# Two slots of the first and third down projections by seven products, in another order of slots

## The chip, the cores and the metric

One Trainium2 chip, of which the kernel uses one core. The metric is the device time of one execution in microseconds (us). Engines: TensorE (PE) multiplies, VectorE (DVE), ScalarE (ACT) and GpSimd (POOL) do the elementwise work, SyncE (SP) issues the loads.

## The reference

Two layers over 256 tokens of 1024 channels in float32. Each layer is

```
x = x + 0.5 * swiglu(rmsnorm(x, norm_ffn1), ffn1_w_in, ffn1_w_out)
z = rmsnorm(x, norm_mix) @ mix_w_in          # 512 + 512 + 512 columns
y = [rmsnorm(s5_group(z[:, :512])), rmsnorm(gmlp_group(z[:, 512:]))]
x = x + y @ mix_w_out
x = x + 0.5 * swiglu(rmsnorm(x, norm_ffn2), ffn2_w_in, ffn2_w_out)
```

with `swiglu(h) = (silu(h @ w_g) * (h @ w_u)) @ w_out`, 2816 hidden channels, and a final rmsnorm. `s5_group` is a diagonal complex state-space recurrence; its transition tables (powers of a complex number per state, and small matrices made from them) depend on the weights alone and are computed in the kernel. Four feed-forward blocks therefore exist, two in a layer; the text calls their down projections (`@ w_out`) the first to the fourth. The first and third belong to `ffn1`, the second and fourth to `ffn2`.

## The kernel before, in words

**Products.** Every float32 product is made of three matmuls of 128 x 512 (function `three`, L508): each operand is split into a high part (float32r) and the rest (`w_hi`, `w_lo`; `h_hi`, `h_lo`), and hi*hi, hi*lo and lo*hi are added in PSUM. ACT makes the high part (a copy, L1024) and DVE the rest (a subtraction, L1338).

**Down projections.** 22 rows (blocks of 128 hidden channels) come in 11 slots of two. In a plain slot each of the two rows has four outputs (two halves of the columns by two halves of the tokens), so 24 matmuls. In a slot by seven products (`seven_rows`) the 2 x 2 blocks of a slot are multiplied in Strassen's manner (Winograd's form): 7 products, so 21 matmuls. It needs sums of the weight blocks (`sums_make`: four subtractions on DVE in a second copy of the slot's weights, which SP loads into an area of its own by `load_sums`; `sums_split`: one copy on ACT and one subtraction on DVE, 2048 wide, for their high and low parts), sums of the activation blocks (`hidden_hi`, `hidden_lo`, `sums_hi`, `sums_lo`), and after the last such slot of a stage a fold of four product banks into the residual `x` (`first_product` on ACT, `fold` on DVE, eight instructions). Before the change slots 2 to 8 of the second and fourth down projections go this way, and no slot of the first and third.

**Order.** Each engine walks the same list of half-steps `h`: 44 for the up projection, then one per row of the down projection. DVE and ACT do at step `h` what is listed for it in this order: the gate, the split of row `h`, the sums' split, the hidden tile's high and low parts, the sums. The split of row n (`split`) waits until row n-4 is done on PE, since the split weights lie in a ring of four halves (`RING`); the raw weights lie in three buffers of two rows (`RAW`), and SP waits for a free one before it loads.

**What else runs in the first and third down projections.** PE turns the last three hidden tiles after row 1 (L614), then the spatial weights (`prep_ws`). Two groups of table transposes (`prep_groups`, L724 and L731) stand after the rows in `GROUPS_AT`, and ACT copies them out three steps later. POOL works through the tables from the beginning of the layer on (`prep_first`, `prep_rest`): the powers for four steps (`bp`, instructions of 256 elements), then `make_tables`, which doubles the cosine and sine tables from 1 to 64 columns (16 to 512 elements), then the diagonal skip weights are added to `m_sb`. Only then does it come to `mix`: the norm of the mixing stage (L1684, `rstd_c`), which ACT needs to copy out the first block of the input projection (`zs`, L1208). DVE transposes that into `u_blk` (L1524), and PE waits for it (`u_done`) with the products that feed the recurrence (L841).

Of the kernel before, what the change touches and what calls it, by code (L numbers as in the profile page):

```python
# [18 lines left out]
FT = FF // P  # L19
# [27 lines left out]
GROUPS_AT = (11, 16)  # L47
# [17 lines left out]
def last_half(p, b):  # L65
# [4 lines left out]


SEVEN = (2, 3, 4, 5, 6, 7, 8)
N7 = len(SEVEN)

AREA = (0, 1, 0, 1, 4, 2, 3)
LOAD_AT = (26, 28, 36, 38, 40, 4 * UB + 8, 4 * UB + 10)
SUMS_AT = ((25, 25), (29, 29), (36, 36), (41, 41), (4 * UB + 3, 4 * UB + 3), (4 * UB + 5, 4 * UB + 6),
           (4 * UB + 9, 4 * UB + 11))
SPLIT_AT = (28, 31, 4 * UB + 9, 4 * UB + 11, 4 * UB + 13, 4 * UB + 15, 4 * UB + 17)

TAIL_AT, TAIL = 4 * UB + 5, (8, 9, 10)
FOLD_AT = 4 * UB + 2 * SEVEN[-1] + 5
# [18 lines left out]
def seven_of(h):  # L101

    slot = (h - DN2) // 2
    return SEVEN.index(slot) if h >= DN2 and slot in SEVEN else None
# [37 lines left out]
def build(nc, a, out):  # L142
    stack = ExitStack()
    with stack:
# [29 lines left out]
        with ExitStack() as first_use:  # L174
            cw = first_use.enter_context(nc.sbuf_tensor("cw", [P, 2, NQ, T + 1, 2, CH], F32))
            eb = first_use.enter_context(nc.sbuf_tensor("eb", [P, NQ, 2, P], F32))
# [33 lines left out]
        hs_end = sb("hs_end", [P, 2, 512], F32R)  # L210
        hid = sb("hid", [P, 4, 2, 256])
# [91 lines left out]
        def hs_hi_of(i):  # L303
            return hs_hi[:, i, :] if i < 5 else hs_hi_last[:, :] if i == 5 else hs_end[:, 0, :]

        def hs_lo_of(i):
            return hs_lo[:, i, :] if i < 6 else hs_end[:, 1, :]

        def sums_full(m):

            i = m % N7
            uses = [q for q in range(N7) if AREA[q] == AREA[i]]
            return s_full[AREA[i]], ((m // N7) * len(uses) + uses.index(i) + 1) * 32
# [26 lines left out]
        def _(sp):  # L340
# [42 lines left out]
            def load_sums(l, h):  # L383

                for i in range(N7):
                    if LOAD_AT[i] == h:
                        m = l * N7 + i
                        if i == 0:
                            sp.wait_ge(half_done, half(l, UP2) + 1)
                        if i in (2, 3):  # L390
                            sp.wait_ge(slo_done, m - 1)
                        if i > 4:
                            sp.wait_ge(half_done, half(l, DN2))
                        k = 2 * SEVEN[i]
                        src = a["ffn2_w_out"][l, k * P:(k + 2) * P, :].rearrange("(t p) m -> p t m", p=P)
                        dst = areas[AREA[i]].rearrange("p (t c m) -> p t c m", t=2, c=2)
                        for c in range(2):
                            sp.dma_start(dst[:, :, 1 - c, :], src[:, :, c * 512:c * 512 + 512]).then_inc(s_full[AREA[i]], 16)

            def load_ffn(l, j):  # L400
# [5 lines left out]
                for b in range(2 if p == 0 else 0, UB):  # L406
                    for kk in range(2):
                        load_up(l, j, w_in, b, kk)
                        if j:
                            load_sums(l, 4 * b + 2 * kk)  # L410
# [12 lines left out]
                for k in range(0, FT, 2):  # L423
                    if j:
                        load_sums(l, 4 * UB + k)
                    if j and k // 2 in SEVEN:
                        load_seven(l, (DNS[j] + k) // 2, w_out, k)
                    else:
                        load_rows(l, (DNS[j] + k) // 2, w_out, k)
                if p == 2 * DEPTH - 1:  # L430
                    sp.wait_ge(slo_done, l * N7 + AREA.index(4) + 1)
# [73 lines left out]
        def _(pe):  # L505
# [137 lines left out]
            def end_rows(l, h, pairs):  # L643
# [11 lines left out]
                pe.wait_ge(p1_done, l + 1)  # L655
# [81 lines left out]
            def seven_rows(l, i, h, k, pairs, extra):  # L737


                s, n = half(l, h) % RING, (l * N7 + i) % 2  # L740
# [7 lines left out]
                for q in range(4):  # L748
                    a_hi.append(hs_hi_of(i)[:, q * P:q * P + P])
                    a_lo.append(hs_lo_of(i)[:, q * P:q * P + P])  # L750
# [8 lines left out]
                def summed(b):  # L759
                    w = slice(b * 512, b * 512 + 512)  # L760
                    return s_hi[:, n, w], s_lo[:, n, w]

                first, last = i == 0, i == N7 - 1
                m = l * N7 + i
# [12 lines left out]
            def ffn(l, j):  # L777
# [11 lines left out]
                for k in range(FT - (END_ROWS if end else 2)):  # L789
                    h = DNS[j] + k  # L790
                    if j and k // 2 in SEVEN:
                        if k % 2 == 0:
                            i = SEVEN.index(k // 2)
                            pe.wait_ge(hlo_done, UB * f + UB)
                            pe.wait_ge(salo_done, l * N7 + i + 1)
                            seven_rows(l, i, h, k, pairs, (bank[2 * c0], bank[2 * c0 + 1], bank[2 * t0], bank[2 * t0 + 1]))
                        continue
                    pe.wait_ge(hlo_done, UB * f + k // 2 + 1)
                    pe.wait_ge(lo_done, half(l, h) + 1)
                    rows_half(half(l, h) % RING, h_hi[:, k, :], h_lo[:, k, :], pairs, k == 0, False).then_inc(half_done, 1)  # L800
                    if k == 1:
                        for b in range(8, UB):
                            hidden_turn(l, j, b)
# [187 lines left out]
        def _(act):  # L991
            A = nc.scalar.activation

            def sums_split(l, h):

                for i in range(N7):
                    if SPLIT_AT[i] == h:
                        m = l * N7 + i
                        act.wait_ge(sb_done, 4 * m + 4)
                        if m > 1:  # L1000
                            act.wait_ge(seven_done, m - 1)
                        A(s_hi[:, m % 2, :], areas[AREA[i]], ACT.Copy).then_inc(shi_done, 1)
# [87 lines left out]
            def hidden_hi(l, j, b):  # L1090
                act.wait_ge(hT_done, UB * (2 * l + j) + b + 1)
                if j and b in SEVEN:
                    m = l * N7 + SEVEN.index(b)
                    act.wait_ge(sa_done, 3 * m)
                    A(a21[:, 0, :], hidden_bank(l, j, b)[:, P:2 * P], ACT.Copy)
                    A(a21[:, 1, :], hidden_bank(l, j, b)[:, P:2 * P], ACT.Copy, scale=-1.0).then_inc(a21_done, 1)
# [3 lines left out]
            def sums_hi(l, b):  # L1100
                m = l * N7 + SEVEN.index(b)
                act.wait_ge(sa_done, 3 * m + 3)
                if m % N7 == 6:
                    act.wait_ge(hid_done, 2 * UB * (2 * l + 2))
                A(hs_hi_of(m % N7), sums_a.rearrange("p i m -> p (i m)"), ACT.Copy).then_inc(sahi_done, 1)

            def first_product(l, j):

                act.wait_ge(seven_done, l * N7 + N7)
                A(sums_b[:, 0, 0:512], bank[2 * ROLES[l, "ffn2"][0]][:, :], ACT.Copy, scale=0.5).then_inc(p1_done, 1)  # L1110
# [44 lines left out]
            def ffn(l, j):  # L1155
# [6 lines left out]
                for h in range(4 if f else 5, 4 * UB + FT + 2):  # L1162
# [3 lines left out]
                    if j:  # L1166
                        sums_split(l, h)
                    if j and h < TAIL_AT and h - 1 in HIDDEN_AT and HIDDEN_AT.index(h - 1) in SEVEN:
                        sums_hi(l, HIDDEN_AT.index(h - 1))
                    if j and h == TAIL_AT:  # L1170
                        for b in TAIL:
                            hidden_hi(l, j, b)
                        sums_hi(l, TAIL[0])
                    elif h in HIDDEN_AT and not (j and h > TAIL_AT):
                        hidden_hi(l, j, HIDDEN_AT.index(h))
                    if j and h == FOLD_AT:
# [143 lines left out]
        def _(dve):  # L1320
# [20 lines left out]
            def sums_make(l, h):  # L1341

                for i in range(N7):
                    m = l * N7 + i
                    q = areas[AREA[i]].rearrange("p (i m) -> p i m", i=4)
                    if SUMS_AT[i][0] == h:
                        dve.wait_ge(*sums_full(m))
# [3 lines left out]
                    if SUMS_AT[i][1] == h:  # L1351
# [5 lines left out]
            def sums_split(l, h):  # L1357

                for i in range(N7):
                    if SPLIT_AT[i] == h:  # L1360
                        m = l * N7 + i
                        dve.wait_ge(shi_done, m + 1)
                        TT(s_lo[:, m % 2, :], areas[AREA[i]], s_hi[:, m % 2, :].bitcast(F32), ALU.subtract).then_inc(slo_done, 1)
# [20 lines left out]
            def norm_in(l, i, h, acc, scales, last_half):  # L1384

                pairs = ROLES[l, stage_of(i)]
                before = l - 1 if i == 0 else l
                if acc == ACC_FFN2:
                    dve.wait_ge(fold_done, 8 * before + 8)
# [56 lines left out]
            def hidden_lo(l, j, b):  # L1446
                if j and b in SEVEN:
                    m = l * N7 + SEVEN.index(b)
# [5 lines left out]
                    TT(sums_a[:, 0:2, :], tiles[:, 0:4:3, :], a21[:, :, :], ALU.subtract).then_inc(sa_done, 1)  # L1454
                    dve.wait_ge(sa_done, 3 * m + 1)
                    TT(sums_a[:, S2, :], sums_a[:, S1, :], tiles[:, 0, :], ALU.subtract).then_inc(sa_done, 1)
                    dve.wait_ge(sa_done, 3 * m + 2)
                    TT(sums_a[:, S4, :], tiles[:, 2, :], sums_a[:, S2, :], ALU.subtract).then_inc(sa_done, 1)
# [5 lines left out]
            def sums_lo(l, b):  # L1464
                m = l * N7 + SEVEN.index(b)
                dve.wait_ge(sahi_done, m + 1)
                TT(hs_lo_of(m % N7), sums_a.rearrange("p i m -> p (i m)"), hs_hi_of(m % N7).bitcast(F32),
                   ALU.subtract).then_inc(salo_done, 1)

            def fold(l, j):  # L1470


                c0, c1, t0, t1_ = ROLES[l, "ffn2"]
                p5, p6, p7 = bank[2 * c0 + 1], bank[2 * t0], bank[2 * t0 + 1]
                p1, u2, u3 = (sums_b[:, 0, i * 512:i * 512 + 512] for i in range(3))
                xb = [[x[:, t, c * 512:c * 512 + 512] for c in range(2)] for t in range(2)]
                n = 8 * l
                dve.wait_ge(p1_done, l + 1)
# [11 lines left out]
            def ffn(l, j):  # L1490
# [7 lines left out]
                for h in range(4 if f else 5, 4 * UB + FT + 1):  # L1498
# [3 lines left out]
                    if j:  # L1502
                        sums_split(l, h)
# [446 lines left out]
```

## Time and profile before

| | us |
|---|---|
| median of 3 runs | 905.18 (905.13 to 905.24) |
| profiled execution | 905.17 |
| its span, first to last instruction | 903.4 |
| PE busy | 895.7 (99%) |
| DVE busy | 631.3 (70%) |
| ACT busy | 512.3 (57%) |
| POOL busy | 372.2 (41%) |

The two stages that the change touches are the first down projection, at 134.0 to 198.4 us of the span, and the third, at 579.0 to 643.2 us. A busy share over the whole span says little of a stage: POOL works mainly in the two `ffn1` blocks and hardly in the `ffn2` blocks.

### The profile page before, as it was taken

What the parts mean: (1) busy time and instruction counts of PE and PEld (TensorE: products, weight loads), DVE (VectorE), ACT (ScalarE), POOL (GpSimd) and SP (SyncE); (2) the same over time, 40 slices, a digit from 0 to 9 for tenths busy, and PEclk for the clock granted to TensorE, in tenths of its full rate; (3) what the DMA queues carried; (4) which work ended last, traced back from release to release, by engine and by line L of the source; (5) the groups of instructions that cost most, each with busy time, mean ns of one, the idle gap of its engine ahead of it and who ended that gap; (6) DMA issues with size and microseconds to landing.
All of it is one profiled execution on the core that took longest, in us unless ns stands there. A gap on an engine that the chain in (4) does not pass through costs nothing.

```text
span 903.4 us, 12906 instructions
## 1 busy us (share of the span) xinstructions
PE 895.7 (99%) x4929; PEld 742.3 (82%) x4929; DVE 631.3 (70%) x745; ACT 512.3 (57%) x747; POOL 372.2 (41%) x574
## 2 busy tenths in 40 slices
PE   9999999999999999999999999999999999999997
PEld 7888888888888888888888888888888888888886
DVE  4555565448976569889865656643888855889897
ACT  6544454458767465656464445444686654656474
POOL 3488999894510000000055889988735100000000
PEclk9999999999999999999999999999999999999999
DMA  9786555554256677875658665555344466786661
GB/s 277 205 267 188 187 186 164 173 176 141 95 186 195 198 247 222 302 237 177 203 170 251 188 188 188 186 186 179 114 176 137 145 206 194 252 279 234 236 218 47
DMA packets 139759, 176.18 MB, mean 195 GB/s; under 512 B 18857, under 2 KB 110129, under 8 KB 139697
## 3 DMA queue, kind: packets, MB, share of 16 engines
q1 hardware_dynamic: 139408, 174.82, 60.5%
q8 instruction: 39, 0.64, 0.3%
q10 hardware_dynamic: 288, 0.53, 0.2%
q14 instruction: 24, 0.19, 0.1%
HBM read 174.28 MB, written 1.05 MB: 194 GB/s over the span
## 4 chain that ended last, share of the span: by engine, by line
PE 99%; DVE 0%; ACT 0%; issue 0%; POOL 0%; POOLq 0%; ACTq 0%
PE bank L509 30%; PE bank L511 30%; PE bank L510 30%; PE bank L614 2%; PE bank L519 1%; PE bank L841 1%; PE bank L869 0%; PE bank L859 0%; PE bank L974 0%; PE bank L882 0%; PE bank L724 0%; PE bank L945 0%; PE bank L731 0%; PE bank L547 0%; PE bank L897 0%; PE bank L564 0%
## 5 line engine op out<-in xcount | busy, mean ns | idle before, releaser
L1338 DVE TENSOR_TENSOR w_lo<-raw,w_hi 128x1024 fp32r<-128x1024 f32 x274 | 345.9, 1272 | 207.9 <-ACT w_hi L1024 207.7
L1024 ACT ACTIVATE w_hi<-raw 128x1024 fp32r<-128x1024 f32 x274 | 288.4, 1061 | 230.7 <-PE bank L511 213.7
L509 PE MATMUL bank<-w_hi,x_hi 128*128 128x512 f32 x856 | 336.7, 393 | 0.0
L511 PE MATMUL bank<-w_hi,x_lo 128*128 128x512 f32 x856 | 333.5, 390 | 0.0
L510 PE MATMUL bank<-w_lo,x_hi 128*128 128x512 f32 x856 | 333.2, 389 | 0.0
L509 PEld LDWEIGHTS bank<-w_hi,x_hi 128*128 128x128 f32 x856 | 160.7, 188 | 35.5 <-issue 2.5
L511 PEld LDWEIGHTS bank<-w_hi,x_lo 128*128 128x128 f32 x856 | 160.6, 188 | 33.9
L510 PEld LDWEIGHTS bank<-w_lo,x_hi 128*128 128x128 f32 x856 | 160.8, 188 | 32.3
L1684 POOL TENSOR_TENSOR rstd_c<-ms_c,neg_half 128x2 f32<-128x2 f32 (+1 forms) x7 | 7.7, 1105 | 392.3 <-DVE ms_c L1382 392.3
L509 PE MATMUL bank<-w_hi,h_hi 128*128 128x512 f32 (+1 forms) x271 | 106.2, 392 | 0.0
L511 PE MATMUL bank<-w_hi,h_lo 128*128 128x512 f32 (+1 forms) x271 | 105.0, 387 | 0.0
L510 PE MATMUL bank<-w_lo,h_hi 128*128 128x512 f32 (+1 forms) x271 | 104.9, 387 | 0.0
L1087 ACT ACTIVATE sil<-bank,rstd_c 128x256 f32<-128x256 f32 x88 | 36.8, 470 | 55.0 <-PE bank L511 55.0
L1675 POOL TENSOR_TENSOR sc<-sc 128x16 f32<-128x16 f32 (+1 forms) x154 | 61.2, 398 | 12.3
L511 PEld LDWEIGHTS bank<-w_hi,h_lo 128*128 128x128 f32 x271 | 50.9, 188 | 10.5
L509 PEld LDWEIGHTS bank<-w_hi,h_hi 128*128 128x128 f32 x271 | 50.9, 188 | 10.4
L510 PEld LDWEIGHTS bank<-w_lo,h_hi 128*128 128x128 f32 x271 | 50.9, 188 | 10.0
L1675 POOL TENSOR_TENSOR pt<-sc,bp 128x256 f32<-128x256 f32 x56 | 54.6, 974 | 4.4
L1443 DVE SCALAR_TENSOR_TENSOR hid<-bank,rstd_c,sil 128x256 f32<-128x256 f32 x88 | 38.5, 479 | 25.3 <-ACT sil L1087 25.3
L1678 POOL TENSOR_SCALAR sc<-sc 128x16 f32<-128x16 f32 (+1 forms) x90 | 33.3, 370 | 7.7
L1675 POOL TENSOR_TENSOR bp<-pt 128x256 f32<-128x256 f32 x32 | 33.5, 1047 | 2.5
L1031 ACT ACTIVATE x_hi<-bank,gains 128x256 fp32r<-128x256 f32 x48 | 18.9, 475 | 18.9 <-PE bank L519 18.4
(251 smaller groups left out, 933.1 us busy)
## 6 DMA issues: line engine op xcount, KB each, us to landing
raw<-in_ffn_w_in SPq DMA_DIRECT2D x172, 512.0 KB
raw<-in_ffn_w_out SPq DMA_DIRECT2D x30, 1024.0 KB
raw<-in_mix_w_in SPq DMA_DIRECT2D x12, 1024.0 KB
raw<-in_mix_w_out SPq DMA_DIRECT2D x8, 1024.0 KB
sums_b<-in_ffn_w_out SPq DMA_DIRECT2D x16, 512.0 KB, 6.9
raw<-in_ffn_w_out SPq DMA_DIRECT2D x14, 512.0 KB
area<-in_ffn_w_out SPq DMA_DIRECT2D x8, 512.0 KB, 6.7
raw<-in_ffn_w_out SPq DMA_DIRECT2D x14, 256.0 KB
```

The costliest lines, as they stand in the source:

```text
L509: mm(o, hi_a, hi_b, start=first, stop=False)
L510: mm(o, hi_a, lo_b, start=False, stop=False)
L511: return mm(o, lo_a, hi_b, start=False, stop=last)
L519: ins = nc.tensor.transpose(turned(pair, j)[:, h * P:h * P + P], x[:, h, k * P:k * P + P], ident[:, :])
L614: ins = nc.tensor.transpose(hidden_bank(l, j, b)[:, c:c + P], hid[:, b % 4, h, ft * P:ft * P + P], ident[:, :])
L1024: A(w_hi[:, n % RING, :], raw[:, s, (n % 2) * 1024:(n % 2) * 1024 + 1024], ACT.Copy).then_inc(hi_done, 1)
L1031: A(x_hi[:, k, :], turned(pair, j), ACT.Copy, scale=gain_of(l, i, k)).then_inc(xhi_done, 1)
L1087: A(sil[:, b % 2, t, :], bank[2 * pair + t][:, 0:256], ACT.Silu, scale=rstd_c[:, t:t + 1]).then_inc(sil_done, 1)
L1338: TT(w_lo[:, n % RING, :], raw[:, s, (n % 2) * 1024:(n % 2) * 1024 + 1024], w_hi[:, n % RING, :].bitcast(F32), ALU.subtract).then_inc(lo_d ...
L1443: STT(hid[:, b % 4, t, :], bank[2 * pair + t][:, 256:512], rstd_c[:, t:t + 1], sil[:, b % 2, t, :], ALU.mult, ALU.mult).then_inc(hid_done, 1)
L1675: link(nc.gpsimd.tensor_tensor(o, x0, x1, op))
L1678: link(nc.gpsimd.tensor_scalar(o, x0, s1, s2, op0, op1))
```

## The change

- Slots 4 and 5 of the first and third down projections go by seven products; they take hidden tiles 8 and 9, and the order of the tiles over the slots is 0, 1, 2, 3, 8, 9, 4, 5, 6, 7, 10.
- Their weight sums lie in areas 2 and 3 (the place of `x_hi` and `x_lo`), loaded at step 4*UB+8 and 4*UB+10 of SP's list once the up projection is done; they are made at steps 4*UB+5 and 4*UB+8 and split at 4*UB+7 and 4*UB+11. The split sums of the first lie over `eb`, those of the second over `x_hi`, `x_lo`; the activations' sums lie over `hid`, their scratch over `sil`.
- A fold stands in these stages too, at step 4*UB+15.
- The first group of table transposes moves from row 11 to row 13 and waits for five instructions of the fold.
- POOL adds the skip weights after the mixing stage's norm and after two memsets, not before the norm.

```diff
-GROUPS_AT = (11, 16)
+GROUPS_AT = (13, 16)
+ORDER = ((0, 1, 2, 3, 8, 9, 4, 5, 6, 7, 10), tuple(range(UB)))
-SEVEN = (2, 3, 4, 5, 6, 7, 8)
+SEVEN = ((4, 5), (2, 3, 4, 5, 6, 7, 8))
+AREA = ((2, 3), (0, 1, 0, 1, 4, 2, 3))
+LOAD_AT = ((4 * UB + 8, 4 * UB + 10), (26, 28, 36, 38, 40, 4 * UB + 8, 4 * UB + 10))
+SUMS_AT = (((4 * UB + 5, 4 * UB + 5), (4 * UB + 8, 4 * UB + 8)),
...
+SPLIT_AT = ((4 * UB + 7, 4 * UB + 11), (28, 31, 4 * UB + 9, 4 * UB + 11, 4 * UB + 13, 4 * UB + 15, 4 * UB + 17))
+FOLD_AT = tuple(4 * UB + 2 * slots[-1] + 5 for slots in SEVEN)
...
+                        if AREA[j][i] in (2, 3):
+                            sp.wait_ge(half_done, half(l, DNS[j]))
...
                         if m == 0:
-                            pe.wait_ge(hlo_done, UB * f + UB)
+                            pe.wait_ge(fold_done, 8 * f + 5)
...
+                if acc == ACC_FFN1:
+                    dve.wait_ge(fold_done, 8 * (2 * before + 1))
...
                 nc.gpsimd.memset(h_im[:, :, 0:1], 0.0).then_inc(ku_done, 1)
+                pool.wait_ge(ku_done, l + 1)
+                prep_tail(l)
```

`prep_tail` is the two POOL instructions that stood at the end of `prep_rest`, with their waits.

## Rows read from the trace of the kernel before

**Rows 1.** Page: busy time by engine; shares of the chain that ended last

```profile
PE 895.7 (99%) x4929; PEld 742.3 (82%) x4929; DVE 631.3 (70%) x745; ACT 512.3 (57%) x747; POOL 372.2 (41%) x574
PE 99%; DVE 0%; ACT 0%; issue 0%; POOL 0%; POOLq 0%; ACTq 0%
```

**Rows 2.** Stretch of the first down projection: length, busy time of each engine

```profile
134.00:198.40 64.40, 64.40 (x361) 53.36 (x360) 30.65 (x29) 30.91 (x41) 56.77 (x100) 1.00 0.51 173
```

**Rows 3.** PE timeline: start, duration, instruction; rows 0, 1, 2, recurrence's products

```profile
134.02 0.39 PE L509 MATMUL bank<-w_hi,h_hi 128*128 128x512 f32 x1
...
139.24 0.40 PE L511 MATMUL bank<-w_hi,h_lo 128*128 128x512 f32 x1
...
141.14 0.47 PE L509 MATMUL bank<-w_hi,h_hi 128*128 128x512 f32 x1
...
215.26 2.95 PE L841 MATMUL bank<-u_blk,eb 128*64 128x64 f32 x93
```

**Rows 4.** DVE groups by form: busy us, mean ns, idle before

```profile
L1333 DVE TENSOR_TENSOR w_lo<-raw,w_hi 128x1536 fp32r<-128x1536 f32 x14 | 24.5, 1753 | 3.3 <-ACT w_hi L1015 3.3
L1363 DVE TENSOR_TENSOR s_lo<-area,s_hi 128x2048 fp32r<-128x2048 f32 x4 | 9.2, 2293 | 1.6 <-ACT s_hi L1002 1.6
L1454 DVE TENSOR_TENSOR sc<-bank,a 128x256 f32<-128x256 f32 x14 | 5.9, 422 | 1.1 <-DVE hs_lo L1467 0.5
L1348 DVE TENSOR_TENSOR area<-area 128x512 f32<-128x512 f32 x4 | 2.7, 684 | 0.0
```

**Rows 5.** DVE timeline of the second down projection: first and last of the fold

```profile
442.51 0.68 DVE L1479 SCALAR_TENSOR_TENSOR sums_b<-bank,sums_b 128x512 f32<-128x512 f32 x1
...
446.83 0.69 DVE L1488 TENSOR_TENSOR x<-x,sums_b 128x512 f32<-128x512 f32 x1
```

**Rows 6.** DVE timeline of the first down projection: splits of rows 5, 6

```profile
140.76 1.26 DVE L1338 TENSOR_TENSOR w_lo<-raw,w_hi 128x1024 fp32r<-128x1024 f32 x1 [1.12 <-ACT w_hi L1024]
...
145.34 1.23 DVE L1338 TENSOR_TENSOR w_lo<-raw,w_hi 128x1024 fp32r<-128x1024 f32 x1 [2.71 <-ACT w_hi L1024]
```

**Rows 7.** POOL timeline, first layer: powers, end of tables, the norm

```profile
144.09 1.32 POOL L1675 TENSOR_TENSOR pt<-sc,bp 128x256 f32<-128x256 f32 x2
145.49 1.68 POOL L1675 TENSOR_TENSOR bp<-pt 128x256 f32<-128x256 f32 x1
...
155.67 0.73 POOL L1675 TENSOR_TENSOR bp<-pt 128x256 f32<-128x256 f32 x1
...
203.44 0.13 POOL L1848 MEMSET decay<- 128x16 f32 x1
...
207.98 1.62 POOL L1684 TENSOR_TENSOR rstd_c<-ms_c,neg_half 128x2 f32<-128x2 f32 x1 [1.23 <-DVE ms_c L1382]
```

**Rows 8.** POOL timeline, second layer: end of powers, 512-element instructions, tables' end

```profile
597.41 0.74 POOL L1675 TENSOR_TENSOR bp<-pt 128x256 f32<-128x256 f32 x1
...
635.43 1.92 POOL L1675 TENSOR_TENSOR pt<-sc,sinn 128x512 f32<-128x512 f32 x1
637.42 2.14 POOL L1675 TENSOR_TENSOR cosn<-pt 128x512 f32<-128x512 f32 x1
...
646.07 0.13 POOL L1848 MEMSET decay<- 128x16 f32 x1
```

**Rows 9.** DVE timeline, second layer: three splits back to back

```profile
634.69 5.96 DVE L1338 TENSOR_TENSOR w_lo<-raw,w_hi 128x1024 fp32r<-128x1024 f32 x3 [6.29 <-ACT w_hi L1024]
```

**Rows 10.** ACT timeline: split of row 9; `zs` of both layers

```profile
152.34 1.06 ACT L1024 ACTIVATE w_hi<-raw 128x1024 fp32r<-128x1024 f32 x1 [1.12 <-PE bank L511]
...
212.71 1.57 ACT L1208 ACTIVATE t<-bank,rstd_c 128x256 f32<-128x256 f32 x4 [1.66 <-PE bank L511]
...
657.54 1.57 ACT L1208 ACTIVATE t<-bank,rstd_c 128x256 f32<-128x256 f32 x4 [1.38 <-PE bank L511]
```

**Rows 11.** Areas of the sums: time from issue to landing

```profile
DMA to landing us min/median/max: 4.6/6.7/7.9
```

More of the change, by code:

```diff
@@ L101, in seven_of, with seven_no, seven_tile @@
 def seven_of(h):
-    slot = (h - DN2) // 2
-    return SEVEN.index(slot) if h >= DN2 and slot in SEVEN else None
+    for j in range(2):
+        if DNS[j] <= h < DNS[j] + FT and (h - DNS[j]) // 2 in SEVEN[j]:
+            return SEVEN[j].index((h - DNS[j]) // 2)
+    return None
+def seven_no(l, j, i):
+    return l * (N7[0] + N7[1]) + j * N7[0] + i
+def seven_tile(j, b):
+    slot = ORDER[j].index(b)
+    return SEVEN[j].index(slot) if slot in SEVEN[j] else None
 def residuals(l, a):
@@ L210, in build @@
         hs_end = sb("hs_end", [P, 2, 512], F32R)
+        with ExitStack() as second_use:
+            hs_first = second_use.enter_context(nc.sbuf_tensor("hs_first", [P, 4, 512], F32R))
         hid = sb("hid", [P, 4, 2, 256])
@@ L301, in gain_out_of, with hs_hi_of, hs_lo_of, s_of @@
             return gains[:, g:g + 1]
-        def hs_hi_of(i):
+        def hs_hi_of(j, i):
+            if j == 0:
+                return hs_first[:, 2 * i, :]
             return hs_hi[:, i, :] if i < 5 else hs_hi_last[:, :] if i == 5 else hs_end[:, 0, :]
-        def hs_lo_of(i):
+        def hs_lo_of(j, i):
+            if j == 0:
+                return hs_first[:, 2 * i + 1, :]
             return hs_lo[:, i, :] if i < 6 else hs_end[:, 1, :]
[L309 to L313, printed above, removed]
+        def s_of(j, i):
+            if j:
+                return s_hi[:, i % 2, :], s_lo[:, i % 2, :]
+            if i == 0:
+                return e_hi[:, :], e_lo[:, :]
+            return x_hi[:].rearrange("p k c -> p (k c)"), x_lo[:].rearrange("p k c -> p (k c)")
+        def sums_scratch(j):
+            if j:
+                return sums_a, a21[:, :, :]
+            flat = sil[:].rearrange("p a t m -> p (a t m)")
+            return (flat[:, 0:4 * P].rearrange("p (i m) -> p i m", i=4),
+                    flat[:, 4 * P:6 * P].rearrange("p (i m) -> p i m", i=2))
+        def fold_area(j):
+            return areas[0] if j else areas[2]
+        def sums_full(l, j, i):
+            t = AREA[j][i]
+            before = l * (AREA[0] + AREA[1]).count(t) + (AREA[0].count(t) if j else 0)
+            return s_full[t], (before + AREA[j][:i + 1].count(t)) * 32
         def turned(pair, k):
@@ L760, in summed @@
                     w = slice(b * 512, b * 512 + 512)
-                    return s_hi[:, n, w], s_lo[:, n, w]
-                first, last = i == 0, i == N7 - 1
-                m = l * N7 + i
+                    return t_hi[:, w], t_lo[:, w]
+                first, last = i == 0, i == N7[j] - 1
+                m = seven_no(l, j, i)
                 c11, c12, c21 = bank[2 * pairs[0]], bank[2 * pairs[1]], bank[2 * pairs[0] + 1]
@@ L992, in _, with sums_split @@
             A = nc.scalar.activation
[L994 to L998, printed above, removed]
+            def sums_split(l, j, h):
+                for i in range(N7[j]):
+                    if SPLIT_AT[j][i] == h:
+                        m = seven_no(l, j, i)
                         act.wait_ge(sb_done, 4 * m + 4)
-                        if m > 1:
+                        if j and i > 1:
                             act.wait_ge(seven_done, m - 1)
-                        A(s_hi[:, m % 2, :], areas[AREA[i]], ACT.Copy).then_inc(shi_done, 1)
+                        if j == 0 and i == 0 and l:
+                            act.wait_ge(e_done, 2 * l)
+                        if j == 0 and i == 1:
+                            act.wait_ge(slo_done, m)
+                        A(s_of(j, i)[0], areas[AREA[j][i]], ACT.Copy).then_inc(shi_done, 1)
             def split(l, h):
@@ L1165, in ffn @@
                     split(l, UPS[j] + h)
[L1166 to L1169, printed above, removed]
+                    sums_split(l, j, h)
+                    if not (j and h >= TAIL_AT):
+                        if h - 1 in HIDDEN_AT and seven_tile(j, HIDDEN_AT.index(h - 1)) is not None:
+                            sums_hi(l, j, HIDDEN_AT.index(h - 1))
+                        if h in HIDDEN_AT:
+                            hidden_hi(l, j, HIDDEN_AT.index(h))
                     if j and h == TAIL_AT:
@@ L1172, in ffn @@
                             hidden_hi(l, j, b)
[L1173 to L1176, printed above, removed]
+                        sums_hi(l, j, TAIL[0])
+                    if h == FOLD_AT[j]:
                         first_product(l, j)
@@ L1339, in split, with sums_make @@
                    w_hi[:, n % RING, :].bitcast(F32), ALU.subtract).then_inc(lo_done, 1)
[L1341 to L1347, printed above, removed]
+            def sums_make(l, j, h):
+                for i in range(N7[j]):
+                    m = seven_no(l, j, i)
+                    q = areas[AREA[j][i]].rearrange("p (i m) -> p i m", i=4)
+                    if SUMS_AT[j][i][0] == h:
+                        dve.wait_ge(*sums_full(l, j, i))
                         TT(q[:, T1, :], q[:, 0, :], q[:, T1, :], ALU.subtract).then_inc(sb_done, 1)
@@ L1355, in sums_make, with sums_split @@
                         TT(q[:, T4, :], q[:, 3, :], q[:, T2, :], ALU.subtract).then_inc(sb_done, 1)
[L1357 to L1363, printed above, removed]
+            def sums_split(l, j, h):
+                for i in range(N7[j]):
+                    if SPLIT_AT[j][i] == h:
+                        t_hi, t_lo = s_of(j, i)
+                        dve.wait_ge(shi_done, seven_no(l, j, i) + 1)
+                        TT(t_lo, areas[AREA[j][i]], t_hi.bitcast(F32), ALU.subtract).then_inc(slo_done, 1)
             def residual(l, acc, pair, last_half, c, t, scale):
@@ L1446, in hidden_lo @@
             def hidden_lo(l, j, b):
-                if j and b in SEVEN:
-                    m = l * N7 + SEVEN.index(b)
+                if seven_tile(j, b) is not None:
+                    m = seven_no(l, j, seven_tile(j, b))
+                    s_a, a_21 = sums_scratch(j)
                     tiles = hidden_bank(l, j, b)[:, :].rearrange("p (i m) -> p i m", i=4)
@@ L1851, in prep_rest, with prep_tail @@
                 make_tables(1, NC)
+            def prep_tail(p):
                 pool.wait_ge(tables_done, p + 1)
```

151 lines of the change are left out of this document (77 added, 74 removed).

## The prediction

> **What bounds the kernel now.** I read the page first: PE is busy for 895.7 us of a span of 903.4, and 99% of the chain that ended last is PE [rows 1]. Whatever takes matmuls away shortens the kernel, as long as nobody comes late for PE. So the second view is the stretch of the first down projection: in 64.4 us PE is busy throughout, DVE 30.65 us and ACT 30.91 us, but POOL 56.77 us, 88% [rows 2]. POOL is off the chain, yet it is nearly full here, and that is where the change puts its work. The third view is the timeline of each engine in this stretch and in the mixing stage behind it: who is late first if DVE gets more to do. The profiled execution took 905.17 us, its span 903.4 and 1.8 around it, and the median is 905.18, so differences in the span can be put on the median as they are.
>
> **What is removed on PE.** In rows 0 and 1 the first and the 24th matmul start at 134.02 and 139.24 [rows 3]: 5.22 over 23 steps is 0.227 us for a matmul. A slot by seven products has 21 in place of 24, so it saves 3 x 0.227 = 0.68; four slots save 2.72 us, 1.36 in each of the two stages. The order of slots costs nothing by itself, since all tiles but 8, 9 and 10 are ready long before.
>
> **What DVE gets.** For each stage: sums of the weights, 2 x 4 subtractions of 0.68; their low parts, 2 x 2.29; three small subtractions for each of two tiles (0.42 for the 256 wide one, I take 0.29 for each of the 128 wide ones, as two thirds of it); two low parts of 512 elements at 0.68; the fold, 4.9 to 5.0 us for eight [rows 4, 5]. It loses four splits of 1.23 and gets two of 1.75 [rows 4, 6]. That is 5.5 + 4.6 + 2.0 + 1.4 + 5.0 - 1.4 = 17 us on top of 30.65, so DVE would be busy for 48 of 63 us. That fits on average. The order decides.
>
> **How DVE and POOL stand to each other.** POOL's `bp` instruction takes 0.73 at 155.67 and 1.68 at 145.49; during the second DVE runs the split at 145.34 to 146.57, and POOL ends 0.60 after it [rows 6, 7]. In the other direction three splits back to back take 5.96 us at 634.69 in place of 3 x 1.2, while POOL's instructions beside them take 1.92 and 2.14 [rows 8, 9]. The two alternate: a DVE instruction of length d with two operands in SBUF waits for POOL's instruction of length p, runs, then POOL's next one runs. The round takes d + p - 0.29: with d 1.23 and p 1.05 or 1.28, DVE's three splits come out at 5.95 from this, and 5.96 was measured. So back to back DVE loses p - 0.19 for each such instruction (0.43 to 0.55 beside POOL's 256-element ones of 0.62 and 0.74 [rows 7], 0.05 beside the shortest) and POOL loses d - 0.37 for each (0.86 for a split).
>
> The Trainium skill, SBUF — State Buffer, section "SBUF: two separate sides", says that DVE and GpSimd share a port pair under an exclusive lock, which a DVE instruction with two SBUF inputs takes for its whole length. The trace agrees in the lengths just named. By that rule the instructions that read a bank of PSUM and one SBUF operand (half of the fold, the tiles' sums) take no lock; if they did, POOL would lose some 1.2 us more in each layer and the time would be about 2 us later than the forecast.
>
> **Walk through DVE's queue, first layer.** Times are of the trace before, since nothing moves until 134. The load for the first sums is issued at 134.0 and lands by 142.9 if it takes the longest 7.9 after two issues [rows 11]; DVE comes to it later, so it costs nothing. The split of row 5 ends at 142.02 [rows 6], the hidden tile with its sums 143.6. POOL has 12 instructions of 256 elements left at 144 (its `bp` of 155.67 is the last of them [rows 7]), so every locked DVE instruction alternates with one. Four weight sums to 147.7; split of row 6 to 149.3; low part to 150.3; tile 9 (PSUM, no lock) to 151.9; split of row 7 to 153.4 (PE needs it at 154.8); the first sums' 2048-wide low part to 156.1; low part to 157.2; tile 10 to 157.7; the split of slot 4, 1.75, to 159.4. PE starts row 2 at 141.14 [rows 3] and would finish row 7 six rows of 2.72 later, at 157.5. It waits 2.0 us for slot 4. Without POOL the same list ends at 156.4 and there is 1.1 of slack. ACT is no reason: it splits slot 4 when row 5 is done at 152.1 (the same signal released it at 152.34 before [rows 10]).
>
> After that POOL's instructions are short. The second sums end at 162.7, the split of slot 5 at 164.4 (needed at 164.3), ACT's high part of the second sums 164.6, DVE's low part 166.9, needed after nine products' matmuls at 166.4. That is another 0.5. Slot 5 ends at 169.7. DVE splits rows 12 to 15 to 171.3 and begins the fold, whose fifth instruction ends at 174.5; PE reaches the table transposes at 175.15, so the new wait for the fold is covered by 0.6 us. Behind it on PE stand the transposes and rows 14 on, whose weights are split; if the fold came a microsecond later it would cost 0.4. The second group of transposes, three rows behind the first in place of five, finds the banks copied out: ACT needs 2.8 us for that and PE's three rows take 8.2. Sum of PE's waits in this stage: 2.5 us.
>
> **What POOL loses.** Locked instructions added in a stage: eight of 0.69 (0.32 each, 2.6), two of 2.29 (3.8), two low parts (0.6), four of the fold (1.3), two splits of 1.75 in place of four of 1.23 (-0.7): together 7.6 us. The tables ended at 203.57 [rows 7]. They would end at 211.2, but by then the mixing stage's splits fall beside them, which before came when POOL was done; four of them cost 0.86 each, so 214.6. Then the norm, 1.62 [rows 7], ends at 216.2. The skip weights no longer stand ahead of it: POOL was busy with them until 206.75 (the norm's idle 1.23 begins there), so their move saves 3.2 here, already in the sum; behind the memsets they end near 219.8, and ACT comes to `m_sb` about then, so at that place I cost them at nothing (0 to 0.5).
>
> ACT needs the norm for `zs`, which began at 212.71 when PE released it [rows 10]. It would now begin at 216.2, 3.5 later, less 0.1 of signal time: the products of the recurrence, at 215.26 before [rows 3], start near 218.7. In the first layer it is therefore POOL that sets the time, +3.4 us, whether or not PE waited in the down projection: 1.36 saved, 2.5 lost there and 2.3 at `u_done`, all within one account.
>
> **Second layer.** POOL begins its tables on PE's signal, so it moves with PE, and it stands better: its last 256-element instruction ended at 598.15 with the turns at 584.5, in the first layer at 156.40 with the turns at 139.5, 3 us closer [rows 7, 8]. By the same walk the 256-element ones run out three DVE instructions earlier, slot 4 waits 1.5 and slot 5 0.4: 1.9 lost, 1.36 saved. The tables ended at 646.2 [rows 8]; plus 7.6 and 3.0 for splits beside them, 656.8, and the norm at 658.4, where `zs` began at 657.54 [rows 10]: +0.9. That is a little more than +0.5, so POOL sets it again, by 0.9.
>
> **Sum.** 3.4 + 0.9 = +4.3: 905.2 + 4.3 = 909.5 us. The bounds: DVE's and POOL's losses from nothing (then -2.72) to 1.5 times the estimate of 7.6 in both layers (+7.6, to 917), of which I hold a third either way likely: 907 to 912. The least certain row is the alternation beside 256-element instructions, since the trace shows it back to back only beside those of 512. SP's queue: the two new loads stand ahead of the split slots' loads and their wait for row 0 is over before the next buffer is free at 137.3, so nothing queues. Traffic grows by 3 MB at half a share of the DMA engines [rows 2]: nothing.
>
> **Rivals.**
> - *All is hidden.* DVE keeps ahead of PE, and POOL's delay stays inside the room it has: `zs` at 211.35 needs the tables by 209.7, so up to 6.1 us of delay, splits beside them included. For it: DVE is busy for only half of the stage and no PE wait is seen there. Against it: 7.6 counted. The time: 905.2 - 2.7 = 902.5.
> - *Only DVE is late.* POOL loses less than that, but PE waits in the down projections: -2.72 + 2.5 + 1.9 = +1.7, 906.9; with half of these waits 904.7. For it: the walk has a slack of 1.1 only.
> - *The fold's wait decides.* If DVE is over 0.6 late at row 13, PE stands there with all banks, and what ACT copies out moves: 1 to 2 us more in each stage, on top of the second rival: 909 to 911, or on the first: 905. I count it inside the forecast's range.
> - *The change doesn't do what it says*: that slots aren't 21 matmuls. The counts are in the code; under 0.01.
>
> **How the numbers follow.** POOL sets the time (907 to 912.5): 0.52. Only DVE late (904.5 to 907.2): 0.22. All hidden (902.3 to 904): 0.21. More than 912.5: 0.05. A change under 0.2% (1.8 us) can't be told from none: faster is below 903.4, which is most of the third case, 0.19; slower is above 907.0, all of the first and last and a little of the second, 0.60; the rest, 0.21, is the same. The range of 8 in 10 reaches from 902.4 to 912.3; the likeliest case's own is 907 to 912.
>
> **What would show it.** In the changed profile: 12 matmuls fewer; an idle time of PE before the first matmul of slot 4 ended by DVE's `w_lo` of L1333's form, about 2.0 and 1.5 us, and about 0.5 in slot 5 ended by `s_lo`; DVE's weight sums at 1.1 to 1.3 us each in the first stage in place of 0.69; the last `decay` memset of POOL near 214.5, and PE waiting for `u_blk` by 2 to 3 us in the first layer and under 1 in the second. No wait before the table transposes. The prediction is wrong if POOL's tables end before 210, or if PE's waits in the two stages sum to less than 1 us.

## Result and the profile after

The changed kernel takes 909.87 us (median of 6 runs, 909.68 to 910.96) beside 905.21 (904.87 to 905.46) for the kernel before: ratio 1.0053 [1.0042, 1.0064], slower by 4.66 us. The profiled execution took 909.68 us, its span is 908.0. Times are medians; one execution of experiment 1, at 994.3 us and a granted clock of 0.851, is left out of its median (902.56 with it).

The page of the changed kernel, busy time by engine and the chain's shares, which answer to [rows 1]:

```profile
PE 895.5 (99%) x4917; PEld 741.0 (82%) x4917; DVE 671.1 (74%) x793; ACT 521.0 (57%) x761; POOL 391.9 (43%) x574
PE 26%; POOL 6%; issue 1%; DVE 1%; ACT 1%; POOLq 0%; ACTq 0%
```

Twelve matmuls are gone. PE's busy time fell by only 0.2, a first hint that some matmuls took longer. DVE has 40 us more, POOL 20 more with the same 574 instructions. The chain was all PE and now leaves it for POOL. Its shares sum to 35% because it can be followed back only to 597.94 us, in the third down projection.

The view of waits for PE (total, times, longest) has two groups that the kernel before did not have; L551 is what L509 was, L886 what L841 was:

```profile
PE bank L551 <- DVE w_lo L1388: 3.3, 2, 1.9
...
PE bank L886 <- DVE u_blk L1581: 1.3, 1, 1.3
```

The windows view of the changed kernel's first down projection, which answers to [rows 2], and of the microseconds behind PE's wait (last columns: granted clock, DMA share, GB/s):

```profile
134.10:197.60 63.50, 61.62 (x340) 50.60 (x339) 47.52 (x50) 34.57 (x48) 57.00 (x85) 0.97 0.56 190
...
160.00:161.00 1.00, 1.00 (x4) 0.75 (x4) 0.96 (x2) 0.00 (x0) 0.66 (x5) 0.59 0.72 66
161.00:162.00 1.00, 1.00 (x3) 0.76 (x3) 0.97 (x2) 0.00 (x0) 0.92 (x2) 0.50 0.66 209
162.00:163.00 1.00, 1.00 (x4) 0.76 (x3) 0.97 (x3) 0.06 (x1) 0.91 (x2) 0.50 0.98 406
```

PE timeline of the changed kernel: end of row 7, slot 4 after its wait, then the recurrence's products ([rows 3] of before), and slot 4 of the third down projection. The products of before are shown ahead of them whole, since their row in [rows 3] is of a view that ended at 218:

```profile
215.26 3.95 PE L841 MATMUL bank<-u_blk,eb 128*64 128x64 f32 x128
```

```profile
159.74 0.47 PE L551 MATMUL bank<-w_hi,h_hi 128*128 128x512 f32 x1 [1.88 <-DVE w_lo L1388]
160.05 0.49 PE L552 MATMUL bank<-w_lo,h_hi 128*128 128x512 f32 x1
...
161.19 0.63 PE L552 MATMUL bank<-w_lo,hs_first 128*128 128x512 f32 x1
161.62 0.63 PE L553 MATMUL bank<-w_hi,hs_first 128*128 128x512 f32 x1
...
219.16 3.95 PE L886 MATMUL bank<-u_blk,eb 128*64 128x64 f32 x128 [1.31 <-DVE u_blk L1581]
...
607.84 0.47 PE L551 MATMUL bank<-w_hi,h_hi 128*128 128x512 f32 x1 [1.46 <-DVE w_lo L1388]
```

DVE timeline of the changed kernel, what stands ahead of slot 4's split (compare [rows 4, 6]):

```profile
143.03 0.68 DVE L1518 TENSOR_TENSOR h_lo<-bank,h_hi 128x512 fp32r<-128x512 f32 x1
143.63 1.04 DVE L1403 TENSOR_TENSOR area<-area 128x512 f32<-128x512 f32 x1
...
146.77 1.11 DVE L1410 TENSOR_TENSOR area<-area 128x512 f32<-128x512 f32 x1
147.80 1.64 DVE L1393 TENSOR_TENSOR w_lo<-raw,w_hi 128x1024 fp32r<-128x1024 f32 x1
...
153.47 2.82 DVE L1418 TENSOR_TENSOR e_lo<-area,e_hi 128x2048 fp32r<-128x2048 f32 x1
...
157.85 1.74 DVE L1388 TENSOR_TENSOR w_lo<-raw,w_hi 128x1536 fp32r<-128x1536 f32 x1
...
161.49 0.69 DVE L1408 TENSOR_TENSOR area<-area 128x512 f32<-128x512 f32 x1
```

The four weight sums of one slot take 0.99 to 1.11 each while POOL's instructions have 256 elements, and 0.69 at 161.49, when they have 16. `h_lo`, which reads a bank, keeps its 0.68 at 143.03 beside the long ones. With POOL's table work left out (experiment 1) the first weight sum takes 0.68 at the same place in DVE's queue, and the split of slot 4 begins at 154.74 in place of 157.85:

```profile
143.93 0.68 DVE L1403 TENSOR_TENSOR area<-area 128x512 f32<-128x512 f32 x1
...
154.74 1.75 DVE L1388 TENSOR_TENSOR w_lo<-raw,w_hi 128x1536 fp32r<-128x1536 f32 x1
```

The Trainium skill (SBUF — State Buffer, section "SBUF: two separate sides") says that a DVE instruction with two SBUF inputs and a GpSimd instruction that reads SBUF take one shared port pair in turn, each for its whole length. The trace agrees: 0.68 for the one with a bank, 1.04 for the one without.

POOL timeline of the changed kernel, first and second layer, which answers to [rows 7, 8]:

```profile
157.88 2.29 POOL L1732 TENSOR_TENSOR bp<-pt 128x256 f32<-128x256 f32 x1
...
215.17 0.13 POOL L1905 MEMSET decay<- 128x16 f32 x1
215.29 1.47 POOL L1741 TENSOR_TENSOR rstd_c<-ms_c,neg_half 128x2 f32<-128x2 f32 x1
...
603.20 0.13 POOL L1889 MEMSET cosn<- 128x16 f32 x1 [0.55 <-ACT ws_raw L1178]
...
660.69 0.13 POOL L1905 MEMSET decay<- 128x16 f32 x1
660.81 1.46 POOL L1741 TENSOR_TENSOR rstd_c<-ms_c,neg_half 128x2 f32<-128x2 f32 x1
```

and ACT's `zs` of the first layer ([rows 10]), released by POOL where PE had released it:

```profile
216.79 1.57 ACT L1263 ACTIVATE t<-bank,rstd_c 128x256 f32<-128x256 f32 x4 [3.23 <-POOL rstd_c L1741]
```

The row at 603.20 is a wait that the kernel before did not have there: in the second layer POOL comes to the tables before ACT has copied the spatial weights (`ws_raw`) and stands for 0.55 us. The chain that ended last runs through it: DVE's sums of tile 9, ACT, `ws_raw`, POOL's tables, the norm, `zs`, `u_blk`.

**The account by layers.** From row 0 of the down projection to the recurrence's products: before 134.02 to 215.26, 81.24, and 81.23 in the second layer; after 134.13 to 219.16, 85.03, and 582.66 to 664.67, 82.01. That is +3.79 and +0.78, 4.57 together, against 4.51 between the two profiled executions. In the second layer PE itself comes 0.6 later to the products (the last matmul ahead of them starts 81.50 after row 0, 80.91 before), and POOL's norm adds the last 0.2. The experiments below use these intervals.

### The profile page after: what moved, and what is told of

The parts are those of the page before. It is cut to its first block and busy times, and to the rows that moved or that the text cites. A ratio compares the mean times of both kernels' runs of the same rounds, so it can differ in the third digit from the quotient of the medians.

```text
span 908.0 us, 12977 instructions
## 1 busy us (share of the span) xinstructions
PE 895.5 (99%) x4917; PEld 741.0 (82%) x4917; DVE 671.1 (74%) x793; ACT 521.0 (57%) x761; POOL 391.9 (43%) x574
## 3 DMA queue, kind: packets, MB, share of 16 engines
HBM read 177.42 MB, written 1.05 MB: 197 GB/s over the span
## 5 line engine op out<-in xcount | busy, mean ns | idle before, releaser
L1393 DVE TENSOR_TENSOR w_lo<-raw,w_hi 128x1024 fp32r<-128x1024 f32 x266 | 336.2, 1276 | 170.7 <-ACT w_hi L1073 170.5
L1073 ACT ACTIVATE w_hi<-raw 128x1024 fp32r<-128x1024 f32 x266 | 279.2, 1061 | 207.9 <-PE bank L553 190.6
L551 PE MATMUL bank<-w_hi,x_hi 128*128 128x512 f32 x856 | 336.7, 393 | 0.0
L551 PEld LDWEIGHTS bank<-w_hi,x_hi 128*128 128x128 f32 x856 | 160.7, 188 | 35.5 <-issue 2.5
L551 PE MATMUL bank<-w_hi,h_hi 128*128 128x512 f32 (+1 forms) x247 | 97.2, 394 | 3.3 <-DVE w_lo L1388 3.3
L553 PE MATMUL bank<-w_hi,h_lo 128*128 128x512 f32 (+1 forms) x247 | 96.1, 389 | 0.0
L552 PE MATMUL bank<-w_lo,h_hi 128*128 128x512 f32 (+1 forms) x247 | 95.9, 388 | 0.0
L1732 POOL TENSOR_TENSOR sc<-sc 128x16 f32<-128x16 f32 (+1 forms) x154 | 66.3, 431 | 12.3
L551 PEld LDWEIGHTS bank<-w_hi,h_hi 128*128 128x128 f32 x247 | 46.5, 188 | 13.5 <-issue 4.1
L553 PEld LDWEIGHTS bank<-w_hi,h_lo 128*128 128x128 f32 x247 | 46.5, 188 | 9.7
L1735 POOL TENSOR_SCALAR sc<-sc 128x16 f32<-128x16 f32 (+1 forms) x90 | 38.0, 422 | 7.7
L1064 ACT ACTIVATE w_hi<-raw 128x1536 fp32r<-128x1536 f32 x18 | 26.8, 1489 | 20.0 <-PE bank L553 18.9
```

The lines of the kernel that those rows point to most:

```text
L551: mm(o, hi_a, hi_b, start=first, stop=False)
L552: mm(o, hi_a, lo_b, start=False, stop=False)
L553: return mm(o, lo_a, hi_b, start=False, stop=last)
L1064: A(w_hi[:, n % RING:n % RING + 2, :].rearrange("p s m -> p (s m)")[:, 0:1536], raw[:, s, 0:1536], ACT.Copy).then_inc(hi_done, 2)
L1073: A(w_hi[:, n % RING, :], raw[:, s, (n % 2) * 1024:(n % 2) * 1024 + 1024], ACT.Copy).then_inc(hi_done, 1)
L1393: TT(w_lo[:, n % RING, :], raw[:, s, (n % 2) * 1024:(n % 2) * 1024 + 1024], w_hi[:, n % RING, :].bitcast(F32), ALU.subtract).then_inc(lo_d ...
```

## Experiments

The kernel before, timed beside them on the same chip, took 905.16 us for the first four, 905.09 for the next four, 905.0 for the last three.

**1 and 2. Without POOL's tables, on either kernel.** All POOL instructions for `bp` and the tables are replaced by memsets, so this part of the computation is left out.

```diff
-                        copy(S(0), S(24))
-                        ... (products that double the tables)
+                        link(nc.gpsimd.memset(cosn[:, :, 1:NC], 0.0))
+                        link(nc.gpsimd.memset(sinn[:, :, 1:NC], 0.0))
```

> The changed kernel; POOL's table instructions (the powers, the bp products and the doublings) are replaced by a few memsets, so what the recurrence computes is left out and the output differs. Theory (the two engines alternate on a shared resource, and POOL is late): both PE waits for slot 4 (1.9 and 1.5 us) and the wait for u_blk go, and the kernel comes out at 905.2 - 2.7 = 902.5 us. Rival (DVE has too much to do in this order by itself): the waits for slot 4 stay, and the time is 905 or more. Second rival (the fold's wait or the moved transposes cost): time above 903.5 with a PE wait at L773.

> The kernel before with the same POOL instructions replaced by memsets (same part of the computation left out). All theories: 905.2, within 0.3 us, since nothing waits for POOL there; it is the base for the run above, so that the difference of the two is the matmuls saved, 2.7 us.

Changed kernel: 902.45 us, 0.9967 [0.9958, 0.9977]; kernel before: 905.25, 0.9998 [0.9989, 1.0008]. The intervals shrink by 1.36 in each layer, and PE waits nowhere in the down projections. So the twelve matmuls are worth what they were counted at, DVE's added work alone costs nothing, and the whole loss of 7.4 us comes from DVE and POOL working at once. Taking POOL's work off the kernel before gives nothing.

**3. Changed kernel with short tables.** Only the last two doublings (the 256 and 512 element instructions of `make_tables`) are memsets, a part left out. DVE meets the same `bp` instructions ahead of slot 4; POOL is early for the norm.

```diff
-                make_tables(1, NC)
+                make_tables(1, NC // 4)
+                link(nc.gpsimd.memset(cosn[:, :, NC // 4:NC], 0.0))
+                link(nc.gpsimd.memset(sinn[:, :, NC // 4:NC], 0.0))
+                make_tables(NC, NC)
```

> The changed kernel, but the last two doublings of the cosine and sine tables (10 to 12 us of POOL) are memsets, so the tables are wrong beyond 16 columns; everything up to them is as it was, POOL is early for the norm. Theory: the waits of PE for slot 4 stay (1.9 and 1.5 us, and the half clock behind the first, 1.7 us), the wait for u_blk goes. First layer -1.36 + 1.9 + 0.4 + 1.7 = +2.6, second -1.36 + 1.5 = +0.1 to +0.5: 907.9 to 908.3 us. If POOL's late norm were the only thing that costs: 902.5. If it cost nothing: 909.9.

907.68 us, 1.0026 [1.0016, 1.0035]. Its waits of PE, and slot 4 with the window that follows:

```profile
PE bank L551 <- DVE w_lo L1388: 3.3, 2, 1.9
...
PE bank L551 <- DVE x_lo L1418: 0.2, 1, 0.2
```

```profile
161.00:162.00 1.00, 1.00 (x7) 0.81 (x5) 0.93 (x3) 0.00 (x0) 0.85 (x2) 1.00 0.94 344
```

The wait for slot 4 stands, the one for `u_blk` is gone: two separate losses. The intervals are +1.51 and +0.64. Starts of matmuls give the parts in the first layer: 2.12 at slot 4 (the listed 1.88 and a slower restart), 0.68 in slot 5, less 1.36. Of the 4.66 us, POOL's late norm thus accounts for 2.2 (909.87 - 907.68), and it hides DVE's lateness behind it in the changed kernel. The expectation was slightly too high because it kept the stretch at half clock, which did not come back in the profiled execution (907.13): seven matmuls in the microsecond, where the changed kernel had three, after a wait of the same 1.88.

**4 and 5. The moves by themselves.** Changed kernel with the skip weights back ahead of the norm; kernel before with only the two moves (table turns at 13 and 16, skip weights late).

```diff
-                pool.wait_ge(ku_done, l + 1)
-                prep_tail(l)          # back to the end of prep_rest
```

> The changed kernel with POOL's two skip-weight instructions back ahead of the norm. Theory (POOL sets the time in both layers): the norm is later by their 2.4 us plus up to one split's 0.9 in each layer, so 909.9 + 2 x (2.4 to 3.3) = 914.7 to 916.5. Rival (POOL is not what PE waits for at the recurrence): 909.9 to 911.

> The kernel before with only two parts of the change: the first group of table transposes at row 13, and the skip weights after the norm. No slot by seven products is added and the order of slots is as before. Theory: nothing, 905.2 within 0.4. Rival (the moved parts cost by themselves): 906 or more, with a PE wait at the second group of transposes or at the recurrence's second half.

917.35 us, 1.013 [1.011, 1.0149]; and 905.29, 1.0000 [0.9991, 1.0009]. Both moves together are worth nothing while POOL has room; the skip weights' alone is worth 7.5 us once it has none. The intervals are +6.57 and +3.66, so 2.8 and 2.9 beyond those of the changed kernel, where [rows 7] gave 3.2. The rest was missed by the expectation: behind a wait of 4.55 the products ran at half clock.

```profile
222.30 6.30 PE L886 MATMUL bank<-u_blk,eb 128*64 128x64 f32 x128 [4.55 <-DVE u_blk L1581]
...
673.08 3.95 PE L886 MATMUL bank<-u_blk,eb 128*64 128x64 f32 x128 [2.94 <-DVE u_blk L1581]
```

```profile
222.00:224.00 2.00, 1.70 (x32) 1.70 (x34) 1.77 (x3) 1.98 (x3) 0.00 (x0) 0.50 0.00 0
```

The first row is 2.35 longer; behind the shorter wait of the second layer the same 128 matmuls took 3.95. Slot 4 waited longer here than in the changed kernel, and its matmuls kept the full clock all the same:

```profile
160.50 0.47 PE L551 MATMUL bank<-w_hi,h_hi 128*128 128x512 f32 x1 [2.29 <-DVE w_lo L1388]
```

```profile
160.00:162.00 2.00, 1.50 (x7) 1.27 (x8) 1.97 (x3) 0.00 (x0) 1.66 (x5) 1.00 0.41 33
```

**6. One slot in place of two** (slot 4 alone in the first and third down projections).

```diff
-SEVEN = ((4, 5), (2, 3, 4, 5, 6, 7, 8))
+SEVEN = ((4,), (2, 3, 4, 5, 6, 7, 8))
```

> The changed kernel with one slot (slot 4) by seven products in the first and third down projections, not two. It saves 6 matmuls, 1.36 us. Theory: POOL loses 4.5 us in place of 7.6 in each layer, so its norm ends near 211.8 where zs could begin at 212.0, and DVE reaches the split of slot 4 about 2 us earlier, which is in time: 903.9 us (903.6 to 904.8). Rival (a fixed cost of the fold or of the new order, whatever the number of slots): 906 or more.

903.78 us, 0.9986 [0.9977, 0.9995]: half of the saving, 0.49 and 0.68 in the intervals, and no wait in the down projections. Slot 4's split begins at 155.04 in place of 157.85 (2.5 earlier after row 0), since tile 9's three sums and their low part no longer stand ahead of it; the four weight sums still do. In the first layer `zs` is still released by POOL's norm, at 212.20, which costs 0.2. The second slot turned a gain of 1.3 into a loss of 4.7.

**7 and 8. Ten POOL copies on ACT.** The copies of `cd` into `cw` between the `bp` products go to ACT at half-steps 34, 37, 39, 40 and 42, on both kernels.

```diff
-                    for g2 in range(2):
-                        ...
-                        copy(cw[...], cd[...])
+                    pool.sem_inc(gen_done, 1)
+                        if h in CW_AT:
+                            cw_copy(l, CW_AT.index(h))
```

> The changed kernel, whole, with POOL's ten copies into cw done by ACT instead, in the up projections' steps 34 to 42. POOL is relieved of some 9 us in each layer ahead of the down projection. Theory: the 256-element instructions are then over when DVE's dense stretch begins, so slot 4 is in time; the norm is about 9 us earlier than in the changed kernel, before zs can begin: the whole gain comes out, 902.5 us (902.3 to 903.5), below both kernels. If only half of POOL's lateness goes: 904 to 906. Rival (DVE's own load): PE still waits for slot 4, 905 or more.

> The kernel before with the same ten copies moved from POOL to ACT. All theories: 905.2 within 0.3 us, so that what the run above gains is not from the copies by themselves.

905.35 us, 1.0003 [0.9994, 1.0011], 2.9 above what was expected; the control 905.4, 1.0005 [0.9996, 1.0015]. The norm is in time in the first layer and 0.2 late in the second, but slot 4 still waits 0.8 in each. POOL's timeline:

```profile
148.05 1.07 POOL L1745 TENSOR_TENSOR bp<-pt 128x256 f32<-128x256 f32 x1
155.04 0.13 POOL L1902 MEMSET cosn<- 128x16 f32 x1 [5.92 <-ACT ws_raw L1189]
```

The 256-element instructions end 11 us sooner than in the changed kernel, at 149.12, but until then they still lie beside DVE's first weight sums (0.99 to 1.11 each) and two splits, so slot 4 is late. And being early, POOL stands at the wait that the changed kernel had touched for 0.55: the tables start only when ACT has prepared the spatial weights, at step 4*UB+8. It loses 5.9 us there, and the last `decay` memset comes only 4.2 sooner after row 0 (76.83 in place of 81.04).

**9. Later slots.** Slots 5 and 6 in place of 4 and 5, with sums, splits and turns moved behind; POOL as in the changed kernel.

```diff
+ORDER = ((0, 1, 2, 3, 4, 8, 9, 5, 6, 7, 10), tuple(range(UB)))
+SEVEN = ((5, 6), (2, 3, 4, 5, 6, 7, 8))
+SUMS_AT = (((4 * UB + 7, 4 * UB + 7), (4 * UB + 10, 4 * UB + 10)),
+SPLIT_AT = ((4 * UB + 9, 4 * UB + 13), ...
+GROUPS_AT = (15, 17)
```

> The changed kernel with the two slots by seven products one place later (slots 5 and 6, the plain slot of tile 4 ahead of them), their sums two steps later, the transposes at rows 15 and 17; POOL's work as in the changed kernel. Theory (two separate lateness terms, and POOL's sets the time): PE no longer waits for DVE at the first of the two slots (1.9 and 1.5 us before, now under 0.5), but the time hardly moves, since POOL still loses 7.6 us and its norm decides: 909.0 to 910. Rival (PE's wait in the down projection is what costs): 906 or less.

914.86 us, 1.011 [1.0096, 1.0123]: the waits in the down projections went, as expected (0.3 left), but the size was missed by 5. Everything is now waited for at one place:

```profile
219.38 6.26 PE L886 MATMUL bank<-u_blk,eb 128*64 128x64 f32 x128 [4.39 <-DVE u_blk L1581]
...
668.33 5.45 PE L886 MATMUL bank<-u_blk,eb 128*64 128x64 f32 x128 [3.19 <-DVE u_blk L1581]
```

```profile
221.00:223.00 2.00, 2.00 (x44) 2.00 (x42) 0.93 (x1) 1.93 (x4) 0.00 (x0) 0.50 0.59 113
...
670.00:672.00 2.00, 2.00 (x48) 2.00 (x48) 0.87 (x1) 1.93 (x4) 0.00 (x0) 0.59 0.60 113
```

The first products start 3.69 later after row 0 than before, nearly as in the changed kernel (+3.79) although PE lost 3.2 less on the way (the last matmul ahead of them starts 80.16 after row 0, 83.33 in the changed kernel): this confirms that POOL sets that point. Then half clock adds 2.31 and 1.50 to the two products. The second interval is +1.9 where the changed kernel had +0.78: POOL's `decay` memset comes 79.90 after row 0 in place of 78.03. POOL reaches its 512-element instructions almost as early after row 0 (67.16, 67.01 in the changed kernel). Two of them then take 1.91 and 1.98 where they took 1.05; first this run, then the changed kernel:

```profile
653.49 1.91 POOL L1732 TENSOR_TENSOR pt<-sc,sinn 128x512 f32<-128x512 f32 x1
...
658.85 1.98 POOL L1732 TENSOR_TENSOR pt<-sc,cosn 128x512 f32<-128x512 f32 x1
```

```profile
650.79 1.05 POOL L1732 TENSOR_TENSOR pt<-sc,sinn 128x512 f32<-128x512 f32 x1
...
655.29 1.05 POOL L1732 TENSOR_TENSOR pt<-sc,cosn 128x512 f32<-128x512 f32 x1
```

That is 1.8 of the 1.9. PE waits less in the down projection, so it is 1.9 ahead here, and DVE's instructions of the mixing stage come earlier and meet more of POOL's longest ones. Together 3.69 + 2.31 + 1.9 + 1.50 = 9.4 of the 9.5 between the profiled executions.

**10 and 11. Both obstacles removed.** Experiment 7 with its copies at 34, 36, 38, 40, 42 and ACT's `prep_ws` two steps earlier, first with slots 4 and 5, then with slots 5 and 6.

```diff
-                        if h == 4 * UB + 8:
+                        if h == 4 * UB + 6:
                             prep_ws(
```

> The changed kernel with the ten cw copies on ACT (one and two steps earlier than in the run of that kind above) and ACT's copy of the spatial weights two steps earlier, so that POOL doesn't stand 5.9 us before the tables. Slots 4 and 5 as in the changed kernel. Theory: POOL's 256-element instructions end 2 to 3 us earlier than there (149.1), three fewer alternate with DVE, PE's wait for slot 4 falls from 0.8 to 0 to 0.4 in each layer: 903.2 to 904.5. If the wait for slot 4 is DVE's own queue: 905.3.

> The changed kernel with all three: cw copies on ACT, the spatial weights' copy two steps earlier, the two slots one place later. Theory: DVE is in time for both slots and POOL for the norm, so all twelve matmuls come out: 902.5 (902.2 to 903.2), as without the tables. If moving the slots later brings the fold too near the transposes at row 15: PE wait there, 903.5 to 905.

With slots 4 and 5: 904.29 us, 0.9994 [0.9985, 1.0003]; POOL's wait for `ws_raw` is gone, and slot 4 waits 0.46 and 0.47. With slots 5 and 6: 902.8 us (902.32 to 903.29, 8 runs), 0.9976 [0.9966, 0.9986]. This is 7.1 us below the changed kernel and 2.2 below the kernel before (2.8 by the profiled executions), nearly or wholly the 2.72 that twelve matmuls are worth. POOL ends its tables 6.4 us sooner, and the products start at 213.57:

```profile
208.75 0.13 POOL L1918 MEMSET decay<- 128x16 f32 x1
208.88 1.46 POOL L1754 TENSOR_TENSOR rstd_c<-ms_c,neg_half 128x2 f32<-128x2 f32 x1
```

```profile
213.57 3.95 PE L889 MATMUL bank<-u_blk,eb 128*64 128x64 f32 x128
```

## Why the prediction was right

- **The matmuls, -2.72.** Experiment 1: -2.71 in the medians, -1.36 in each interval.
- **The account is POOL's: +3.4 and +0.9.** Measured +3.79 and +0.78, and `zs` names POOL's `rstd_c` as its releaser. Experiment 9 holds this up: less waiting in the down projection did not bring the products forward. The rival in which all is hidden is what the kernel does without POOL's work, 902.45, so it failed on the alternation and nothing else. That of DVE alone late is experiment 3, 907.68 against 906.9.
- **The size of the alternation.** The tables were forecast to end 11.0 later; the last memset moved by 11.7, 0.11 of it a later start. It was forecast at 214.5 to 214.6 and came at 215.17; in the second layer it was to end at 656.8, and 660.82 less the 3.80 by which row 0 came later is 657.02. The norm was forecast to end at 216.2 and ends at 216.76; this 0.5 covers the 0.4 by which the first layer missed. The first four weight sums took 0.99 to 1.11, at or under the low end of 1.1 to 1.3.
- **DVE's walk.** The split of slot 4 was to end at 159.4; it ended at 159.59. The wait was to be 2.0 and 1.5, and was 1.88 and 1.46. Slot 5's 0.5 does not show in the changed kernel, where PE was slowed ahead of it; in experiment 3 it cost 0.68. In the second layer it was to be 0.4 and was 0.2.
- **The fold's wait.** Its fifth instruction ended at 175.09 (forecast 174.5), and PE came to the transposes at 176.41 without a wait, 1.26 us later than forecast because of slot 4's slow stretch. It was covered, by 1.3; without that stretch, in experiment 3, by 0.6 (174.60 and 175.20), as forecast.
- **Skip weights at nothing at their new place, 3.2 saved at the old.** Experiment 4: 2.8 and 2.9, and 2.35 more of clock.
- **What the prediction left out** is PE's clock. The stretch after the wait at slot 4 cost 1.6 us by the starts of its matmuls. For this reason one sign did not come as forecast: PE's wait for `u_blk` in the first layer was to be 2 to 3 us and was 1.31, since PE came later to it. The time did not move because POOL set it in that layer: two of the six executions of the changed kernel ran at a mean granted clock of 1.0 in place of 0.996 and took 909.81 and 909.99 us all the same. That the omission cost nothing is luck. With POOL in time it would have been the next error, as it was in the expectations of experiments 4 and 9.

## What to carry to other kernels

Before work is put on a half idle engine, look at what its neighbour does in the same microseconds: DVE had room for 17 us here and POOL's twelve per cent of idle time were the limit, through instructions that lengthen each other. Price it by rounds, from rows where the two stand back to back, and count the delayed engine's next deadline too. When an engine is freed, look for the wait it will meet next (5.92 us for `ws_raw`) before counting the gain. When one comes earlier, look at what its work then lies beside (1.8 us on POOL in experiment 9).

## What the runs showed of the hardware

Where DVE and POOL both have work with two operands in SBUF, they lengthen each other: a weight sum took 0.99 to 1.11 us beside POOL's 256-element instructions, 0.68 with that work left out; the subtraction that reads a bank kept its 0.68 beside them.

The granted clock of TensorE fell to 0.50, its 1.2 GHz level, behind some waits in mid kernel and not behind others. It fell around waits of 4.55, 4.39 and 3.19 us ahead of the recurrence's products (6.30, 6.26 and 5.45 us in place of 3.95; for the last the two microseconds' mean is 0.59), and after 1.88 at slot 4 of the changed kernel, where eight starts came 0.43 apart in place of 0.227. It stayed at 1.00 after 2.94 and after 2.29 in experiment 4, after 1.46, and after the same 1.88 in experiment 3. The length of the wait alone does not decide it, and no run here shows what does. Beside its own length, a wait of 1.9 to 4.6 us cost here either nothing more or 1.5 to 2.4 us.
